# Prompt attention by pairs of heads on array halves, and compression pieces among the decode's key turns and scores

**Trace summary.** How to read it: one execution, slowest core, us unless ns; L and a number is a source line. 1 busy time by engine, 2 the same in 40 slices (tenths; PEclk the granted TensorE clock), 3 DMA queues, 4 the chain that set the end, 5 groups by cost and what they waited for, 6 DMA issues and landing times. The chain is left out here.

```text
span 2367.7 us, 37231 instructions
## 1 busy us (share of the span) xinstructions
PE 2049.8 (87%) x13268; PEld 1543.9 (65%) x13268; DVE 815.0 (34%) x1939; ACT 671.5 (28%) x1449; POOL 67.3 (3%) x147
## 2 busy tenths in 40 slices
PE   5999888958998899977888888789998499997996
PEld 3775354423346677765666666679986399995764
DVE  2001153360110455542333333321114644445234
ACT  1111010220001466642333333321113344453232
POOL 0000000000000000000000000000000211110001
PEclk8999989978996899998899999989999699998998
DMA  8442201726220000006655555412222123332121
GB/s 294 151 178 73 71 11 66 225 96 200 74 73 21 4 1 0 0 19 180 182 157 159 157 159 156 149 47 72 87 74 94 36 73 87 89 89 63 63 71 65
DMA packets 196270, 228.64 MB, mean 97 GB/s; under 512 B 21591, under 2 KB 142364, under 8 KB 195859
## 3 DMA queue, kind: packets, MB, share of 16 engines
q1 hardware_dynamic: 196158, 227.24, 30.6%
HBM read 211.68 MB, written 23.85 MB: 99 GB/s over the span
## 5 line engine op out<-in xcount | busy, mean ns | idle before, releaser
L199 PE MATMUL ps<-h_high,up_split_weights 128*128 128x272 f32 x1408 | 235.8, 290 | 6.5 <-DVE h_low L187 6.5
L199 PEld LDWEIGHTS ps<-h_high,up_split_weights 128*128 128x128 f32 x1408 | 199.7, 190 | 6.6 <-issue 6.6
L237 PE MATMUL ps<-weights,h_fm 128*128 128x512 f32 (+1 forms) x400 | 175.2, 599 | 9.2 <-DMA rope_table<-in_rope 9.2
L2267 PE MATMUL ps<-ffn_out_split_weights,ffn_out_split_lhs 128*128 128x512 f32 (+1 forms) x660 | 156.6, 400 | 5.5 <-DVE ffn_out_y L2323 5.5
L2267 PEld LDWEIGHTS ps<-ffn_out_split_weights,ffn_out_split_lhs 128*128 128x128 f32 (+1 forms) x660 | 115.8, 176 | 47.2 <-issue 7.5
L199 PE MATMUL ps<-h_low,up_split_weights 128*128 128x272 f32 x704 | 145.9, 289 | 0.0
L237 PEld LDWEIGHTS ps<-weights,h_fm 128*128 128x128 f32 (+1 forms) x400 | 69.5, 176 | 114.1 <-issue 104.7
L598 PE MATMUL ps<-h_fm,weights 128*128 128x272 f32 x512 | 123.9, 401 | 1.6 <-ACTq L653 1.6
L1463 PE MATMUL ps<-dc_segments_fm,cmp_w_sb 64*128 64x128 f32 x2048 | 120.8, 274 | 0.0
L1463 PEld LDWEIGHTS ps<-dc_segments_fm,cmp_w_sb 64*128 64x128 f32 x2048 | 116.2, 188 | 4.0 <-issue 4.0
L598 PEld LDWEIGHTS ps<-h_fm,weights 128*128 128x128 f32 x512 | 97.8, 193 | 30.8 <-issue 7.6
(11 more groups left out here) (445 smaller groups left out, 3258.0 us busy)
## 6 DMA issues: line engine op xcount, KB each, us to landing
weights<-in_cache_cmp_kv SPq DMA_DIRECT2D x128, 256.0 KB, 2.9
slc_pages<-in_cache_slc_kv SPq DMA_DIRECT2D x256, 128.0 KB, 2.1
weights<-in_w_in SPq DMA_DIRECT2D x13, 2048.0 KB, 8.2
weights<-in_w_up SPq DMA_DIRECT2D x44, 512.0 KB, 4.6
ada_rest_weights<-in_w_ada SPq DMA_DIRECT2D x16, 1024.0 KB, 7.4
weights<-in_w_down SPq DMA_DIRECT2D x10, 1024.0 KB, 5.1
mlstm_fm_then_residual<-in_state_C SPq DMA_DIRECT2D x8, 1024.0 KB, 6.3
out_s_C<-c_new SPq DMA_DIRECT2D x8, 1024.0 KB, 8.8
```

What stands on the lines that cost most here:

```text
L199: last = pe.matmul(out(half), a[:, k, c0:c0 + P], b[:, k, half * HALF:(half + 1) * HALF], start=k == 0 and n == 0, stop=k == KT - 1 and n ...
L237: last = pe.matmul(ps[0:rows(t), (at + t) % 5, 0:width], lhs[:, k, cols(t)], w[:, k, c0:c0 + width], start=k == 0, stop=k == ktiles - 1)
L2267: last = pe.matmul(s.ps[0:rows(t), t, :], x[:, k, cols(t)], w[:, k, :], start=k0 + k == 0 and term == 0, stop=k0 + k == ktiles - 1 and ter ...
```

**Old kernel.**

| what | us |
|---|---|
| median of 3 runs | 2374.6 (2367.97 to 2379.68) |
| profiled execution, its time | 2369.48 |
| profiled execution, its span | 2367.7 |
| TensorE busy / VectorE busy / ScalarE busy, whole span | 2049.8 / 815.0 / 671.5 |
| mean granted TensorE clock, share of full speed | 0.914 |
| first prompt score starts | 794.06 |
| last weighing of the prompt starts / output turn starts | 1045.48 / 1048.94 |
| first page turn of the decode starts | 1071.11 |
| last decode output copied from the accumulators | 1552.4 |

**Reference program.**

```python
def compress(kv, w1, pe, w2):          # blocks of 32 rows at stride 16 -> one row
    seg = kv[:, :nseg * CMP_STRIDE].reshape(B, nseg, CMP_STRIDE, 2, A_KV_HEADS, A_HEAD_DIM)
    first = jnp.einsum('bnskgd,ksde->bnkge', seg[:, :-1], w1[:, :CMP_STRIDE])
    second = jnp.einsum('bnskgd,ksde->bnkge', seg[:, 1:], w1[:, CMP_STRIDE:])
    pe_bias = jnp.einsum('ksd,ksde->ke', pe, w1)
    hid = jax.nn.gelu(first + second + pe_bias[:, None, :])
    return jnp.einsum('bnkge,kef->bnkgf', hid, w2)

def nsa_block(q, gates, qpos, cmp_kv, slc_blocks, win_kv, win_pos):
    p_c = masked_softmax(jnp.einsum('bqgrd,bjgd->bgrqj', qg, cmp_kv[:, :, 0]), cmp_end[None, :] <= qpos[:, None])
    o_c = jnp.einsum('bgrqj,bjgd->bqgrd', p_c, cmp_kv[:, :, 1])
    imp = jnp.einsum('bgrqj,js->bgqs', p_c, coverage(n_cmp, n_slc))
    ...
    _, idx = lax.top_k(score, min(SLC_TOPK, n_slc))
    ...
    p_s = masked_softmax(s_s, mask_s).reshape(B, A_KV_HEADS, A_GROUP, Q, kk, SLC_BLOCK)
    o_s = jnp.einsum('bgrqkl,bgqkld->bqgrd', p_s, sel[..., 1, :])
    p_w = masked_softmax(jnp.einsum('bqgrd,bwgd->bgrqw', qg, win_kv[:, :, 0]), mask_w)
    o_w = jnp.einsum('bgrqw,bwgd->bqgrd', p_w, win_kv[:, :, 1])
    o = g[..., 0:1] * o_c + g[..., 1:2] * o_s + g[..., 2:3] * o_w
```

**Modification.** Position rows and the second compression weights are loaded a block earlier, the gate rows are waited for only by VectorE in the decode, and stores of new rows are waited for at the end of the prompt attention. The position bias uses both row halves of the array. The prompt attention handles two heads in a pair, one on each row half for the scores and one on each column half for the weighing, accumulates the three branches in one bank, feature-major, with gates and sums already multiplied into the probabilities, and needs no turn of the output. Page table, constants and the first sequence's pages are loaded in the prompt attention. In the decode, four score chunks and the window chunk share one bank, and the next sequence's page turns and compression products are dealt out in quarters.

```diff
-            sp.wait_ge(w_in_, 16 * (2 + QR // R))
-            sp.wait_ge(s.w1_in, 16 * 8)
...
-            pe.wait_ge(w_in_, 16 * (2 + QR // R))
-            pe.wait_ge(s.w1_in, 16 * 8)
-            pe.transpose(s.ps[0:AD, 0, 0:64], pe_rows[:], s.ident[0:64, 0:64]).then_inc(turned_pe, 1)
+            pe.wait_ge(s.small_in, 16 * 10)
+            for odd in range(2):
+                last = pe.matmul(s.ps[AD * odd:AD * (odd + 1), 0, 0:AD], s.pe_rows[:], s.ident[0:AD, 0:AD], start=True, stop=True)
+            last.then_inc(turned_pe, 1)
...
+                for n in range(STRIDE):
+                    for odd in range(2):
+                        half, at = n // (STRIDE // 2), 2 * (n % (STRIDE // 2)) + odd
+                        r = slice(AD * odd, AD * (odd + 1))
+                        last = pe.matmul(s.ps[0:AD, 1 + 2 * odd, kv:kv + 1], s.w1[r, kv, at, half, :], peT[r, kv, half, at:at + 1],
+                                         start=n == 0, stop=n == STRIDE - 1)
...
     def tensor_first(self, pe, source, loaded, t=0):
 
         for u in range(self.units + 1):
-            if u < self.units:
-                if u % 2 == 0:
-                    loaded(u // 2)
-                self.tensor_turn(pe, source, t, u)
-            if u > 0:
-                self.tensor_mix(pe, t, u - 1)
+            if u < self.units and u % 2 == 0:
+                loaded(u // 2)
+            for q in range(self.quarters):
+                if u < self.units:
+                    self.tensor_turn(pe, source, t, u, q)
+                if u > 0:
+                    self.tensor_mix(pe, t, u - 1, q, self.quarters)
 
...
+def load_pages(sp, s, b, h):
+
+    cache = s.args["cache_cmp_kv"]
+    pages = s.ring.whole[:].rearrange("p (n c) -> p n c", n=NPAGE)
+    for n in range(NPAGE // 2):
+        pg = NPAGE // 2 * h + n
+        page = sp.value_load(s.ptab[0:1, bass.ds(b * NPAGE + pg, 1)], min_val=0, max_val=cache.shape[1] - 1)
+        sp.dma_start(pages[:, pg, :], cache[0, bass.ds(page, 1)].rearrange("o n x g d -> (o n) (x g d)")).then_inc(s.cmp_in[h], 16)
...
+            sp.wait_ge(s.const_in, 96)
+            for h in range(2):
+                load_pages(sp, s, 0, h)
+            sp.wait_ge(s.new_stored, 16 * (6 + NB))
...
+            def score(n):
+
+                r, p, i, br = UNITS[n]
+                if n >= 2:
+                    pe.wait_ge(exped, 2 * n - 2)
+                for o in range(2):
+                    h = slice(AD * o, AD * (o + 1))
+                    rhs = s.kc_p[h, p, :] if br == 0 else s.kT[h, br - 1, p, 0:keys(n)]
+                    pe.matmul(s.ps[:, S_BANK(n, o), 0:keys(n)], s.qT[h, p, r, cols(i)], rhs, start=True, stop=False)
+                for o in range(2):
+                    bank = s.ps[:, S_BANK(n, o), :]
+                    out, mask = (bank[:, 0:PCMP], cmp_add[:, i, :]) if br == 0 else (bank[:, keys(n) - P:keys(n)], causal[:])
+                    pe.matmul(out, eye[:], mask, start=False, stop=True).then_inc(scored, 1)
+
+            def turn(n):
+
+                for o in range(2):
+                    pe.wait_ge(scaled, 2 * n + o + 1)
+                    if n >= 1:
+                        pe.wait_ge(moved, 2 * n + o - 1)
+                    for j, w in blocks(n):
+                        last = pe.transpose(s.ps[0:w, T_BANK(o), P * j:P * (j + 1)], held(n, o)[:, P * j:P * j + w], s.ident[:])
+                    last.then_inc(turned, 1)
+
+            def weigh(n):
+
+                r, p, i, br = UNITS[n]
+                pe.wait_ge(moved, 2 * n + 2)
+                if n % FULL == 0 and n >= 2 * FULL:
+                    pe.wait_ge(copied, n // FULL - 1)
+                for j, w in blocks(n):
+                    for o in range(2):
+                        g = 2 * p + o
+                        v = s.vc_p[:, AD * g:AD * (g + 1)] if br == 0 else \
+                            s.kv[:, j, 512 * br + 256 + AD * g:512 * br + 256 + AD * (g + 1)]
+                        last = pe.matmul(s.ps[AD * o:AD * (o + 1), O_BANK(n), cols(i)], v,
+                                         pT[0:w, 2 * (n % 3) + o, P * j:P * (j + 1)],
+                                         start=br == 0, stop=br == 2 and j == i)
+                last.then_inc(weighed, 1)
+
+            for n in range(N + WEIGH):
+                if n < N:
+                    score(n)
+                if n >= WEIGH:
+                    weigh(n - WEIGH)
+                if TURN <= n < N + TURN:
+                    turn(n - TURN)
 
...
+            def exponent(n):
+
+                for o in range(2):
+                    u = 2 * n + o
+                    act.wait_ge(maxed, u + 1)
+                    if n >= DEEP:
+                        act.wait_ge(turned, u - 2 * DEEP + 1)
+                    act.activation(held(n, o)[:, 0:keys(n)], s.ps[:, S_BANK(n, o), 0:keys(n)], ACT.Exp,
+                                   bias=nmax[:, u % 16:u % 16 + 1],
+                                   accum_out=sums[:, n // 3 % 4, o, n % 3:n % 3 + 1]).then_inc(exped, 1)
+
+            def move(n):
+
+                w, width = (PCMP, P) if UNITS[n][3] == 0 else (P, keys(n))
+                if n >= 3:
+                    act.wait_ge(weighed, n - 2)
+                for o in range(2):
+                    act.wait_ge(turned, 2 * n + o + 1)
+                    act.copy(pT[0:w, 2 * (n % 3) + o, 0:width], s.ps[0:w, T_BANK(o), 0:width]).then_inc(moved, 1)
+
+            for n in range(N + TURN):
+                if n < N:
+                    exponent(n)
...
+            def weights(t):
+
+                r, p, i, _ = UNITS[3 * t]
+                k = t % 2
+                dve.wait_ge(exped, 6 * t + 6)
+                link(dve.tensor_scalar(alpha[:, k], sums[:, t % 4], TINY, None, ALU.max))
+                link(dve.reciprocal(alpha[:, k], alpha[:, k]))
+                gate = s.branch_gates[:, i, :].rearrange("q (p o h x) -> q p o h x", p=2, o=2, h=R)[:, p, :, r, :]
+                link(dve.tensor_tensor(alpha[:, k], alpha[:, k], gate, ALU.mult))
+
+            def scale(n):
+                br, k = UNITS[n][3], n // 3 % 2
+                for o in range(2):
+                    out = held(n, o)[:, 0:keys(n)]
+                    dve.tensor_scalar(out, out, alpha[:, k, o, br:br + 1], None, ALU.mult).then_inc(scaled, 1)
+
+            def finish(n):
+
+                r, p, _, _ = UNITS[n]
+                dve.wait_ge(weighed, n + 1)
+                for o in range(2):
+                    last = dve.tensor_copy(s.hat[AD * (r % 2):AD * (r % 2 + 1), 2 * (2 * p + o) + r // 2, 0:SEQ],
+                                           s.ps[AD * o:AD * (o + 1), O_BANK(n), :])
+                last.then_inc(copied, 1)
+
+            for n in range(N + WEIGH + 1):
+                if n < N:
+                    largest(n)
...
+            def next_pages(i, h):
+                sp.wait_ge(comp.turned, i * comp.turns + comp.turns // 2 * (h + 1))
+                load_pages(sp, s, i + 1, h)
...
+                next_pages(i + 1, 0)
...
+                def turn_pages(u, q):
+                    if more:
+                        if u % 2 == 0 and q == 0:
+                            pe.wait_ge(cmp_in[u // 2], b * HALF_IN + 2 * HALF_IN)
+                        comp.tensor_turn(pe, source, b + 1, u, q)
+
+                def mix(u, q):
+                    if more:
+                        comp.tensor_mix(pe, b + 1, u, q, 4)
+
...
+                def score(c):
+
+                    pe.wait_ge(k_moved, b * KU + (2 * c + 2 + K_MOVED))
+                    if c > 0:
+                        pe.wait_ge(s_read, b * CHUNKS + c)
+                    for p in range(2):
+                        last = pe.matmul(s.ps[PAIR * p:PAIR * (p + 1), 4, :], qb[:, p, :], kT[:, c % 2, p, :], start=True, stop=True)
+                    last.then_inc(scored, 1)
...
                 turn_keys(0)
+                turn_pages(0, 0)
                 turn_keys(1)
+                turn_pages(0, 1)
+                turn_pages(0, 2)
                 score(0)
+                turn_pages(0, 3)
                 pe.wait_ge(c_prob, b + 1)
                 for k in range(2):
                     last = turn(s.ps[0:NCMP, 5, 192 + QR * k:192 + QR * (k + 1)], sc[:, k, :], k == 0)
                 last.then_inc(c_turned, 1)
+
+                turn_pages(1, 0)
+                mix(0, 0)
+                turn_pages(1, 1)
+                mix(0, 1)
                 pe.wait_ge(c_copied, b + 1)
                 pe.matmul(s.ps[0:QR, 5, 320:320 + NBLK + 1], pcT[:, 0, :], cover[:], start=True, stop=True).then_inc(imp_done, 1)
+                turn_pages(1, 2)
+                mix(0, 2)
+                turn_keys(2)
                 pe.wait_ge(imp_copied, b + 1)
                 pe.matmul(s.ps[:, 5, 360:360 + NBLK + 1], same_gt[:], imp[:, 0, :], start=True, stop=True).then_inc(imp_done, 1)
+                turn_pages(1, 3)
+                mix(0, 3)
+                turn_keys(3)
+                for q in range(4):
```

(161 more changed lines are left out.)

446 lines of the change are left out of this document (149 added, 297 removed).

**Estimate beforehand.** TensorE was taken to bound nearly all of one serial stretch, projection end to decode, with a few bare waits. Savings of 35 + 75 + 45 = 155 us gave 2220 us, between 2165 and 2275.

**Effect.** New time over old: 0.9665, so faster.

The kernel takes 2293.01 us (median of 4 runs, 2289.98 to 2297.92), the kernel before 2371.94 us (4 runs): a ratio of 0.9665, 95% interval 0.9633 to 0.9698, so faster by 79 us, about half of the 155 us forecast and above the range given, 2165 to 2275 us.

A forecast was written before the change was run, and what follows sets the result against it.

The forecast's parts named there:

- the decode: Decode of eight sequences: next compression's pieces fill softmax gaps, 55.3 to 49 us a step, about 45 us over seven steps.
- The prompt attention: Prompt stage: scores on row halves, weighing on column halves, no output turn; estimated 185 us, a gain of about 75.
- TensorE's work: Prompt attention: TensorE's work would fall from about 260 us to 150 to 180.
- The bare waits: Bare waits and small pieces, projection end to decode: gate rows, position bias and first pages, together about 35 us saved.
- the gate rows: Before the position work: TensorE's wait of 10.76 us nearly goes, as weights are loaded long before; 10 us saved.
- the position bias: 128 one-column products, 13.81 us; on two row halves about 7 expected, so another 6 us saved.
- the first pages: The wait of 18.48 us for them goes, since they arrive during the prompt attention.
- the output turn: Prompt attention: this turn goes too; no size of its own, within the stage's gain of about 75 us.
- the front: Before the prompt attention: 10 us from the gate rows' wait and 6 us from the position bias.

**Why the prediction was right about the direction and wrong about the size.**

**The main cause: in the decode, SyncE, which issues the loads, sets the step, and I had looked only at the other engines.** I forecast that dealing out the next sequence's compression would shorten a sequence from 55.3 to 49 us and save 45 us. The decode gained nothing; it went from 481.3 to 485.3 us. SyncE issues 50 page and window transfers per sequence one behind another, a page about every 1.1 to 1.2 us whether it has 256 or 128 KB. With the loop's own steps a round takes 60.2 us, before and after the change. The old engines' round of 58.1 us was 2 us shorter than that, which the loads' head start covered for eight sequences. The new order of work is shorter on TensorE, which then stood about 9 us per sequence for key pages and ran the first turns behind each stand at the lower clock.

With the value loads alone moved to GpSimd's queue the changed kernel took 2233.31 us, 60 us less. The round fell to 49.0 us, and the mean per sequence, which the forecast went by, from 55.5 to (1412.8 - 1076.5)/7 = 48.0 us. The same move in the kernel before was worth 0.3%, its round staying at 58.1 us. So the gain on the engines was there, 7.3 us a sequence where I forecast 6.3. The failing step was to count it in full without asking what SyncE's queue could deliver. Exchanging the order of the loads on the one queue left the round at 60.3 us and moved the wait to other pages: it is not a matter of place in the queue. Nor of bytes: with two queues the mean rate rose from 159 to 184 GB/s.

One reading was off besides. The 55.3 us is a mean of six rounds of 58.1 us and a last sequence of about 38 (7 x 55.3 - 6 x 58.1), which has no next compression. I took it for the length of every step.

What misled: the DMA column of the stretches, 0.54 busy and 157 GB/s, reads like room to spare. It tells of the 16 engines that move the data, not of SyncE, which hands the work out and has its own rows. The Trainium skill's page "Perfetto Trace Analysis", section "Optimizing DMA Performance", lists just this as a bound of its own: an issuing sequencer whose track is solid with DMA slices, beside the DMA engines themselves. This trace agrees on the bound, with 50 transfers filling a 60.2 us round, but not on the look of it: the DMA issue is only 0.33 us of each 1.12, and the look-up of the page's number and the address work fill much of the rest.

**The prompt attention: the mechanism was right, its size was not.** I forecast 185 us because products on row halves or column halves would run side by side. They do: 32 weighing products of 128 columns took 1.97 us, 62 ns each, where 16 of 64 columns took 2.00 us before, 125 ns each. But the stage, from 253.4 us, came only to 214.4 us. The term that was mis-sized is TensorE's work: I put it at 150 to 180 us, and it was 203.9. VectorE with 141.1 and ScalarE with 144.3 us are not full.

What I left out is the price of mixing shapes. Each pair of heads goes through scores on row halves, a mask on the full array, a weighing on column halves and a turn on the full array, four changes of array shape, 96 times. With the mask alone moved onto the row halves of the scores, the stage took 203.9 us, 10.5 us less. Part of that is a higher granted clock. Over 21 pairs that both kernels ran at full clock, the change took 0.11 us a pair off TensorE's busy time and 0.063 us off the stage's, about 6 us for all 96. The same price shows elsewhere: a unit of 16 page turns and 64 compression products took 1088.06 - 1082.39 = 5.67 us in one piece each before, and 4 x 1.68 = 6.72 us dealt out in quarters after, both at a clock of 1.00: 1.05 us for six more changes, 0.17 us each. These are the rows of the kernel before:

```profile
1082.39 3.84 PE L1463 MATMUL ps<-dc_segments_fm,cmp_w_sb 64*128 64x128 f32 x64
1086.16 1.97 PE L1449 MATMUL ps<-ident_sb,weights 128*128 128x128 f32 x16
1088.06 4.18 PE L1463 MATMUL ps<-dc_segments_fm,cmp_w_sb 64*128 64x128 f32 x70
```

At 0.11 to 0.17 us, 4 x 96 changes would come to 42 to 65 us of TensorE's work, an estimate, where the stage missed the forecast by 29 us. Only the mask's change was taken away by itself, and the stage kept little more than half of what TensorE saved, so for the other three the price is worked out and not shown. The Trainium skill's page "TensorEngine Tiling (Array Packing)", section "Key Properties", says that a change of tiling mode drains TensorE; these rows fit that and add a price.

The clock has a part in the miss as well. The 60 ns per product behind the forecast came from rows at a granted clock of 1.00, and this stage ran at 0.92, which takes about 17 us of its 214.4, an estimate from that mean. The stage before ran at 0.95 and by the same estimate lost 13. How the 29 us divide between clock, shapes and waits stays open.

**The bare waits: right.** The stand of 10.76 us for the gate rows shrank to 1.72, the position bias went from 13.81 to 6.99 us as forecast, and the first score came 21.3 us earlier, of which I had counted 16. In the two runs of the changed kernel with moved loads, whose code is the same up to there, it came at 778.80 and 780.47 us, 15.3 and 13.6 us earlier, so the surplus lies within the spread of the traces. The stand of 18.48 us for the first pages is gone, and with the output turn the stretch between prompt and decode fell by 21.6 us. I had put the pages at 18.5 and the turn into the prompt's sum.

**The sum.** Forecast were 16 for the front, 18.5 for the pages, 75 for the prompt with its output turn and 45 for the decode. Measured were 21.3, 39.0 for the prompt stage, 21.6 for turn and pages, and -4.0 for the decode. With the second queue the kernel took 2233 us, near the 2220 forecast, but that nearness is partly luck: from its first page turn at 992.37 to its last output copy at 1412.8 us the decode then took 420.4 us, 60.9 less than before where 45 were forecast, and this made up for much of what the prompt lacked.

**What to carry to other kernels.**

Before engine work in a loop is shortened, count the transfers that the loop issues on each queue and multiply by the spacing of the queue's own issues. Once a head start is used up that product is a floor for the loop, and a DMA share of one half does not speak against it. Halves of the array do run side by side, but each change between full and split use had a price here, so work of one shape is better kept together than finely mixed. Before two traces of a stage are compared, compare their granted clocks: of 10.5 us that a stage seemed to gain here, some 4 went with the clock. When a filled gap brings nothing, look for the round that has stayed the same to a few tenths of a microsecond: that is what holds the loop.

**What the runs showed of the hardware that was not expected.**

- SyncE issued pages of 256 KB every 1.16 us and of 128 KB every 1.12 us. The DMA issue is 0.33 us of that and the look-up of the page's number 0.27. What the loop gains with fewer such instructions was not tried.
- GpSimd's queue issued a page with its looked-up address about every 1.24 us (1128.59 - 1127.35), beside SyncE's. SyncE's own compression pages kept their spacing beside it, (8.57 - 0.34)/7 = 1.18 us.
- A stand of 9.20 us took TensorE's granted clock from 1.00 to 0.50, and the four turns that ran at the lower level behind it took 1.06 us instead of 0.66.
- Taking one of the four changes of array shape from a pair was worth 0.11 us of TensorE's work and 0.063 us of the stage; six more per unit in the compression cost 0.17 us each.
